# Attention by query blocks outside and head pairs inside, exponentials as the stationary operand, twelve output tiles inside it

## What was changed

The loop order of attention is turned: block `P` is now query block `P // 4` and head pair `P % 4`, with keys and values of all four pairs kept. In the V product the exponentials become the weights (128x128) and V with one column of ones moves, 65 columns per product, eight products per step; a product of zeros clears the accumulators. The denominator is then one number per query, and VectorE divides and gates in query-major form; four transposes (`y`) bring the result back. From block 4 on, each block also makes one output tile of the query block before, with its norm and store; four tiles are left after the last block. Keys and queries of the first block move into the middle stage (`ak`, `aqn`, `aqr`), za is made token-major. In the front the last eight x tiles are normalised on GpSimd, and the order of the first two token blocks changes.

```diff
             def product(g):
                 P, a, s = g // 18, (g % 18) // 9, g % 9
-                hp = P // 4
+                hp = P % 4
...
+                if s == 0:
+                    eng.matmul(bank_of[4 + a][:, 0:264], lhsT=zero, rhs=finite, start=True, stop=False)
                 for k in range(2):
                     kt = 2 * s + k
-                    m = eng.matmul(ACC[a], lhsT=Vp[hp % 2][:, kt, 64 * a:64 * a + 128], rhs=PT[g % 3][:, k, :], start=(kt == 0),
-                                   stop=(kt == NT - 1))
+                    for t in range(4):
+                        m = eng.matmul(ACC[a][:, t, 0:65], lhsT=PT[g % 3][:, k, 128 * t:128 * t + 128], rhs=VA[:, kt, 2 * hp + a, 0:65],
+                                       start=False, stop=(kt == NT - 1 and t == 3))
                 m.then_inc(t_pv, 1)
...
             def end(j):
-                eng.tensor_copy(out=rden[r, :], in_=ACC[a][64 - 64 * a:128 - 64 * a, :]).then_inc(v_end, 1)
-                eng.tensor_tensor(out=Oz[r, :], in0=ACC[a][r, :], in1=ycatT[r, hp, qs], op=ALU.mult).then_inc(v_end, 1)
-
-            def divide(P):
-                e.wait_ge(v_end, 5 * P + 4)
-                eng.reciprocal(out=rden[:], in_=rden[:]).then_inc(v_end, 1)
+                eng.reciprocal(out=rd[:, a, :], in_=ACC[a][:, :, 64:65].rearrange("p t o -> p (t o)")).then_inc(v_end, 1)
...
+                for t in range(4):
+                    m = eng.scalar_tensor_tensor(out=Ot[:, t, 64 * a:64 * a + 64], in0=ACC[a][:, t, 0:64], scalar=rd[:, a, t:t + 1],
+                                                 in1=ycatT[:, hp, q0 + t * 128 + 64 * a:q0 + t * 128 + 64 * a + 64], op0=ALU.mult, op1=ALU.mult)
+                m.then_inc(v_end, 1)
...
+KV_AT = (1, 3, 5, 6, 8, 10, 12, 13, 14, 16)
+OUT_AT = {0: (4,), 1: (5,), 2: (6,), 3: (7,), 4: (0,), 5: (1, 2), 6: (3,)}
 for g in range(18 * 16 + 2):
     P, r = g // 18, g % 18
...
+        if r == 4 and P >= 1:
+            add("y", P - 1)
+        if r in (7, 9) and P < 15:
+            add("qn" if r == 7 else "qr", P + 1)
+        if P < 3 and r in KV_AT:
+            i = KV_AT.index(r)
+            add("k" if i < 5 else "v", P + 1, i % 5)
...
+        if P >= 4:
+            for hf in range(2):
+                for k in OUT_AT.get(r - 9 * hf, ()):
+                    steps.append(("op", (P - 4, hf, k)))
+            if r in (8, 17):
+                steps.append(("oadd", (P - 4, r // 17)))
+        if P >= 5:
+            for at, what in ((0, "ostat"), (1, "ors"), (2, "odev"), (6, "ofin")):
+                if r == at:
+                    steps.append((what, P - 5))
...
+for lt in (2, 3):
+    for hf in range(2):
+        steps.append(("tail", (lt, hf, (4, 5, 6, 7, 0, 1, 2, 3))))
...
-            for lt in range(16):
-                output(lt)
+                elif what == "op":
+                    j, hf, k = n
...
+                    m = output(j, OUT, hf, (k,))
+                    if k == 3:
+                        m.then_inc(t_o, 1)
...
+    first = [("ak", b, 0) for b in range(5)] + [("aqn", 1, 0), ("aqr", 1, 0)]
+    for i, task in enumerate(first):
+        projC.insert(17 + 3 * i, task)
     projs = projA + projB + projC
...
             eng.memset(Vtm[:, :, :, 128:130], 1.0).then_inc(p_set, 1)
-            e.wait_ge(v_xn, 12)
+            eng.memset(mhalf[:], -0.5).then_inc(p_xrs, 1)
+
+            def normalise(i):
...
+                for t in range(2):
+                    ti = 2 * i + t
+                    eng.tensor_scalar(out=xn[ti % 4], in0=xt[ti % 6], scalar1=nm[:, ti:ti + 1], scalar2=stats[:, ti, 1:2],
+                                      op0=ALU.add, op1=ALU.mult).then_inc(p_xn, 1)
+
+            normalise(5)
             eng.dma_start(out=WBa[:, :, 0:416], in_=win_v[:, :, 0:416]).then_inc(d_wba, 16)
-            e.wait_ge(v_xn, NT)
+            for i in range(6, 9):
+                normalise(i)
...
-            for j in range(5):
+            project(0)
+            project(1)
+            conv(0)
+            tokens("v", 0)
+            transposes(3)
+            gates(0)
+            tokens("k", 0)
+            transposes(4)
+            for j in range(2, 5):
                 project(j)
```

More of the change, by code:

```diff
@@ L111, in build_nc @@
     rope2 = sb("rope2", [128, T_LAT])
+    Q0 = [sb("Q0%d" % a, [128, 512], BF16) for a in range(2)]
     sm = ExitStack()
@@ L163, in build_nc @@
             groups += [("v", j - 1, f) for f in range(ntile(j - 1))]
-        if j >= 2:
-            groups.append(("g", j - 2, 0))
-            groups += [("k", j - 2, f) for f in range(ntile(j - 2))]
+        if j == 1 or j >= 3:
+            i = 0 if j == 1 else j - 2
+            groups.append(("g", i, 0))
+            groups += [("k", i, f) for f in range(ntile(i))]
     groups += [("gate", 0, 0), ("g", 4, 0)] + [("k", 4, f) for f in range(4)]
@@ L208, in _ @@
             for i in range(6, NT):
-                e.wait_ge(v_xn, i - 5)
+                if i < 16:
+                    e.wait_ge(v_xn, i - 5)
+                else:
+                    e.wait_ge(p_xn, i - 15)
                 load(i)
@@ L261, in transposes @@
             def transposes(i):
-                e.wait_ge(v_xn, 2 * i + 2)
+                if i < 5:
+                    e.wait_ge(v_xn, 2 * i + 2)
+                else:
+                    e.wait_ge(p_xn, 2 * i - 8)
                 e.wait_ge(a_uT, i - 1)
@@ L280, in project @@
                     m.then_inc(t_ring, 1)
-                    if f < 2 and 1 <= j < 4:
-                        transposes(2 * j + 1 + f)
+                    if f in (1, 3) and 2 <= j < 4:
+                        transposes(2 * j + 1 + f // 2)
             def conv(j):
@@ L527, in _, with x_feature, v_tokens @@
             modulate(1)
[L528 to L533, removed]
+            def x_feature(j, f):
+                t0, N, c0 = xcols(j)
+                bk = done("x", j, f)
+                eng.tensor_copy(out=xmT[:, f, c0:c0 + N], in_=bk[:, 0:N]).then_inc(v_ring, 1)
+            def v_tokens(j):
+                t0, N, c0 = xcols(j)
+                for f in range(1, ntile(j), 2):
+                    bk = done("v", j, f)
+                    eng.tensor_copy(out=Vtm[:, t0 // 128 + f, :, 0:128], in_=bk.rearrange("p (h n) -> p h n", n=128)).then_inc(v_ring, 1)
@@ new lines, in gate_rows, with k_tokens @@
+            def gate_rows(j):
+                t0, N, c0 = xcols(j)
+                bk = done("g", j, 0)
+                eng.tensor_tensor(out=gts[:, t0 // 128:(t0 + N) // 128, :],
+                                  in0=bk[:, 0:N // 8].rearrange("p (t n) -> p t n", n=16),
+                                  in1=bgb[:].unsqueeze(1).to_broadcast([128, N // 128, 16]), op=ALU.add).then_inc(v_ring, 1)
+            def k_tokens(j):
+                t0, N, c0 = xcols(j)
+                for f in range(1, ntile(j), 2):
+                    bk = done("k", j, f)
+                    eng.tensor_copy(out=Ktm[:, t0 // 128 + f, :, :].rearrange("p h n -> p (h n)"), in_=bk.bitcast(BF16)[:, 0:512]).then_inc(v_ring, 1)
@@ L534, in _ @@
+            x_feature(0, 1)
+            x_feature(0, 3)
+            x_feature(1, 1)
+            statistics(3)
+            statistics(4)
+            x_feature(1, 3)
+            normalise(3)
+            normalise(4)
+            v_tokens(0)
+            gate_rows(0)
+            k_tokens(0)
+            statistics(5)
+            modulate(2)
+            statistics(6)
+            for j in range(2, 7):
                 for f in (1, 3):
                     if j < 5:
-                        t0, N, c0 = xcols(j)
@@ L537, in _ @@
-                        bk = done("x", j, f)
-                        eng.tensor_copy(out=xmT[:, f, c0:c0 + N], in_=bk[:, 0:N]).then_inc(v_ring, 1)
+                        x_feature(j, f)
                     if j < 3:
[L540 to L545, removed]
+                        statistics(7 + f // 2)
@@ L550, in _ @@
                                       op=ALU.add).then_inc(v_ring, 1)
[L551 to L559, removed]
+                if j >= 3:
+                    gate_rows(j - 2)
+                    k_tokens(j - 2)
     sm2.close()
@@ L608, in build_nc @@
     for kind, b, f in projs:
-        w = "v" if kind == "kr" else "a"
-        np_[w] += 1
-        pfree.append((w, np_[w]))
+        mine = ("a", "v") if kind == "ak" else ("v",) if kind in ("kr", "aqn", "aqr") else ("a",)
+        for w in mine:
+            np_[w] += 1
+        pfree.append((mine[-1], np_[mine[-1]]) if kind != "ak" else ("av", (np_["a"], np_["v"])))
     pno = {k: g for g, k in enumerate(projs)}
@@ L1058, in fold @@
-    def fold(t, j):
-        return t.rearrange("p (a n) -> p a n", n=128 if j in (0, 6, 8) else 256)
-    ACC = [bank_of[4], bank_of[5]]
-    AUX = [bank_of[6], bank_of[7]]
+    st6o = sbx(sa, "st6o", [128, 4, 6])
+    mvo = [sbx(sa, "mvo%d" % i, [128, 2]) for i in range(2)]
+    mvt = [sbx(sa, "mvt%d" % i, [128, 4]) for i in range(4)]
```

(171 more changed lines are left out.)

583 lines of the change are left out of this document (286 added, 297 removed).

## What the kernel has to compute

```python
def hybrid_layer(...):                     # per batch element: 2048 latent tokens, 256 context tokens
    # adaLN-modulated input, one projection whose columns feed two head groups
    (qn, qr, kn, kr, v), (xc, q, k, vm, gf, gb), (z_a, o_m, z_m) = stream_tensors(h * (1 + scale) + shift, *weights)
    ...                                    # the same for the context tokens
    att = block_attention(qn, qr, cat(kn_c, kn), cat(kr_c, kr), cat(v_c, v))   # 8 heads, 64+32 dims, 2304 keys
    ...                                    # bidirectional mLSTM, 4 heads of 128: h_f, h_b
    hb = layer_norm_per_head(sigmoid(o_m) * (h_f + h_b)) * mh_g + skip * xc
    y = cat(att * silu(z_a), hb * silu(z_m)) @ w_out                           # 1024 x 1024
    return layer_norm(ALPHA * h + gate * y) * ln_g + ln_b                      # h = layer_norm(x) * g + b

def one_block(qn_i, qr_i):                 # softmax over the keys, no mask
    s = qn_i @ kn.T + qr_i @ kr.T
    return softmax(s * scale) @ v
```

## Where the time went without the edit

| what | value |
|---|---|
| median of 3 runs (lowest, highest) | 699.19 us (695.12, 739.94) |
| profiled execution, its own time | 694.15 us |
| its span on the slowest core | 692.6 us |
| busy TensorE / its weight loads | 599.7 / 290.8 us |
| busy VectorE / ScalarE / GpSimd | 474.5 / 475.9 / 322.2 us |
| granted TensorE clock, mean of a core | 0.949 to 0.964 |

### Profiler output for the unedited kernel

The page is one execution under the profiler, slowest core; times in us unless marked ns, Lnnn a source line. Parts: engine busy times, 40 slices in busy tenths (PEclk is TensorE's granted clock), DMA queues, the critical chain, the costliest instruction groups (busy, mean ns, idle before and its releaser), DMA issues.

```text
span 692.6 us, 12750 instructions; the slowest of 8 cores (687.5 to 692.6 us)
## 1 busy us (share of the span) xinstructions
PE 599.7 (87%) x3735; PEld 290.8 (42%) x3735; DVE 474.5 (69%) x1114; ACT 475.9 (69%) x725; POOL 322.2 (47%) x339
## 2 busy tenths in 40 slices
PE   0344889886889999996999999999999999999994
PEld 0332444643445555552444434443444333334441
DVE  2747854336886567776388768876887666657887
ACT  1211574644666466564899999999999999984554
POOL 5000000042445422214155565656777777756997
PEclk9956899879999999997899999999999999999998
DMA  8997634050009340006790021001101111001333
GB/s 179 190 145 231 161 54 72 2 93 1 0 1 165 23 62 1 1 2 50 101 220 2 1 92 32 1 1 64 37 24 32 61 62 32 0 1 62 123 152 151
DMA packets 32754, 46.47 MB, mean 67 GB/s; under 512 B 9232, under 2 KB 23568, under 8 KB 32496
## 3 DMA queue, kind: packets, MB, share of 16 engines
q1 hardware_dynamic: 16816, 31.52, 16.3%
q0 software_dynamic: 15872, 14.14, 14.6%
HBM read 50.37 MB, written 8.39 MB: 85 GB/s over the span
## 4 chain that ended last, share of the span: by engine, by line
PE 50%; ACT 1%; issue 1%; DVE 1%; DVEq 0%; ACTq 0%
PE pair L1354 20%; PE pair L1370 18%; PE pair L1394 7%; PE pair L1338 2%; ACT PT L1427 1%; PE pair L1392 1%; PE pair L1329 1%; PE pair L1324 1%; PE pair L1319 1%; DVEq L1141 0%; DVE st6o L1571 0%; DVE Q L1495 0%; ACT Vp L1138 0%; DVE qnT L1556 0%; ACT qnT L1457 0%
## 5 line engine op out<-in xcount | busy, mean ns | idle before, releaser
L1427 ACT ACTIVATE PT<-pair 128x1024 bf16<-128x1024 f32 x288 | 277.5, 1021 | 15.1 <-PE pair L1354 12.6
L1370 PE MATMUL pair<-PT,Vp 128*128 128x512 bf16 x576 | 171.5, 379 | 0.3 <-ACT PT L1427 0.3
L1354 PE MATMUL pair<-Q,Kh 128*128 128x512 bf16 x288 | 87.1, 385 | 2.6 <-DVE Q L1495 2.2
L1354 PE MATMUL pair<-Q,Kn 128*128 128x512 bf16 x288 | 85.4, 377 | 0.5 <-ACT PT L1427 0.2
L1370 PEld LDWEIGHTS pair<-PT,Vp 128*128 128x128 bf16 x576 | 55.7, 97 | 70.0 <-issue 2.7
L892 ACT ACTIVATE Cs<-Cst,Et 128x129 bf16<-128x129 f32 x128 | 41.1, 394 | 49.6 <-DVE Cst L979 49.6
L696 POOL TENSOR_TENSOR Vw<-Vtm,wt 128x516 bf16<-128x516 bf16 x36 | 38.0, 1059 | 68.3 <-PE pair L820 67.3
L1394 PE MATMUL pair<-wout,ycatT 128*128 128x512 bf16 x256 | 60.5, 379 | 0.0
L785 PE MATMUL pair<-uT,WBb 128*128 128x512 bf16 x256 | 60.4, 379 | 0.0
L278 PE MATMUL pair<-uT,rope 128*128 128x512 bf16 (+1 forms) x160 | 38.4, 401 | 14.1 <-ACT xmT L429 9.2
L1517 DVE RECIPROCAL rden<-rden 128x512 f32<-128x512 f32 x15 | 50.1, 3342 | 0.0
(11 more groups left out here) (242 smaller groups left out, 1156.3 us busy)
## 6 DMA issues: line engine op xcount, KB each, us to landing
extra<-x SPq DMA_DIRECT2D x8, 512.0 KB, 8.0
ycatT<-w_ada POOLq DMA_DIRECT2D x4, 1024.0 KB, 28.4
out<-rope SPq DMA_DIRECT2D x8, 512.0 KB, 2.7
uT<-x SPq DMA_DIRECT2D x7, 512.0 KB, 4.4
out<-qnT SPq DMA_DIRECT2D x7, 512.0 KB, 2.6
Kh<-x SPq DMA_DIRECT2D x6, 512.0 KB, 10.5
qnT<-x SPq DMA_DIRECT2D x4, 512.0 KB, 6.0
WBb<-w_in POOLq DMA_DIRECT2D x2, 1024.0 KB, 9.5
```

The source lines that it names most:

```text
L1354: m = eng.matmul(SC[g % 2][:, 512 * k:512 * k + 512], lhsT=Kp[hp % 2][a][:, kt * 128:kt * 128 + 128], rhs=Qp[P % 2][a][:], start=True, sto ...
L1370: m = eng.matmul(ACC[a], lhsT=Vp[hp % 2][:, kt, 64 * a:64 * a + 128], rhs=PT[g % 3][:, k, :], start=(kt == 0), stop=(kt == NT - 1))
L1427: eng.activation(out=PT[n % 3][:].rearrange("p k t -> p (k t)"), in_=SC[n % 2][:], func=AF.Exp, scale=ATT_SCALE).then_inc(a_exp, 1)
```

## A guess before measuring

ScalarE's exponentials were taken to pace attention, TensorE fitting under them. From 696 us, 42 (tail) + 7 (seam) + 4 (front) - 3 (first blocks) = 50 us less gave 646 us, 80% range 630 to 668.

## On the chip

The kernel needs nearly the same time, 0.5% more.

The changed kernel took 698.76 us (median of 18 runs, 696.35 to 725.63) against 695.15 us for the kernel before in the same rounds (median of 18): ratio 1.005, 95% interval 1.0029 to 1.0071. The longest run, 725.63 us, in which two cores ran at a clock of 0.88, is not in the ratio. The profiled execution's slowest core is core 5 in both kernels, 692.6 us before and 696.9 us after, so the two traces are compared core by core there.

| core 5, us | before | after | difference |
|---|---|---|---|
| front, to the first product of the middle stage | 137.8 | 132.0 | -5.8 |
| middle stage, to the first exponential of attention | 191.0 | 192.0 | +1.0 |
| attention, first exponential to the end of the last | 290.5 | 343.5 | +53.0 |
| tail, last exponential to the end | 73.3 | 29.4 | -43.9 |
| sum | 692.6 | 696.9 | +4.3 |

The account below looks back on a forecast made before the run.

Parts of the forecast that it names:

- attention: Attention, first to last exponential: length kept, give or take, with 3 us added for the first blocks.
- tail: After attention: 4 of 16 output tiles stay, about 30 us instead of 72, so minus 42.
- seam: Stretch where TensorE worked 9.24 of 15 us at clock 0.56: about 7 us back, first keys and queries made earlier.
- front: Front of the kernel: of TensorE's 9.21 us wait there, 4 us counted as gained.
- Attention keeps its length, give or take: Attention blocks: TensorE's 16.9 us of work per block stays under the 17.5 us of the exponentials.
- The first blocks: Start of attention, K and V of all head pairs made and VectorE crowded: 3 us added.
- The turned product: V product in attention: 65 columns with a fresh 128x128 weight take about 28 ns, a step 0.65 us.
- strongest counter-case: Attention: weight loads of about 97 ns show in full, step 1.21 us, total near 780 us; chance of slower 0.03.

## Afterwards

### Why the prediction was wrong

The forecast was 646 us, 50 us less than before; the kernel took 698.76 us, 0.5% more. Its sum had four terms (attention, tail, seam, front); the one for attention failed, and a price in the middle stage was missing.

- **The step that failed, and the main cause.** "Attention keeps its length, give or take" with 3 us added for the first blocks: it grew by 53.0 us (290.5 to 343.5 on core 5). The step compared TensorE's work per block, 16.9 us, with ScalarE's 17.5 and put GpSimd and VectorE at nothing. The twelve tiles inside attention bring their sums and norms, and more residual work than stood there before, into the streams of these two engines, which run in program order and wait for each other. With the twelve tiles left out, attention took 295.5 us and the kernel 647.0: the tiles cost 48 us inside attention, a little more than the 43.9 us they saved behind it.
- **Not TensorE's room.** With 12 of a tile's 16 products left out attention stayed at 343.4 us: the budget that was compared did not decide. It was close, all the same: with both hold-ups below taken away TensorE was busy 116.0 of 120 us, and a block took 18.9 us in place of the 17.5 of the exponentials. Whether TensorE sets this rest is open.
- **Two hold-ups.** First, the copy of the next block's query projection stood on VectorE behind a tile's last norm step, which waits for GpSimd's inverse root; TensorE, with one bank of its accumulator memory left for such products, waited about 1.8 us for it per block and ScalarE up to 2.5. Second, from block 8 on GpSimd spent 10 to 11 us of a block of some 23 us on the residuals of two tiles, ahead of the inverse root of the mLSTM's norm; VectorE waited for that root, and behind VectorE's step stood the addition that gives TensorE the bank of the output tile back. With the residual arithmetic of all tiles cut to one column in 256 attention fell to 323.1 us; with the norm step moved behind the copy it fell only to 341.8; with both to 306.0. The gains do not add up, 1.7 and 20.4 us alone and 37.5 together, since TensorE, let through at the first, waited at the second.
- **The first blocks**, where all keys and values are made, cost some 7 us where the forecast had 3: even without tiles three blocks took 18.9, 20.8 and 20.8 us against 17.9 later.
- **The tail** was right: forecast 42 us less, measured 43.9 (73.3 to 29.4).
- **The turned product** was right: forecast 28 ns for a fresh 128x128 weight and 65 columns, measured eight in 0.24 us on the chain, 30 ns. The strongest counter-case, that the weight loads would show in full and the total would reach 780 us, did not come about. "TensorE: Matmul & The Clock Gate" of the Trainium skill, section on weight-path modes, says that a load of 128 weights that are not fp32 goes by a fast path, measured at about twice the plain rate. The trace agrees that such a load is short, as four loads with 2 columns each passed in 0.10 us; no run here has the plain rate to compare it with.
- **Front and seam** were forecast at 11 us together and gave 4.8 on core 5 (4.3 to 9.7 on the four cores read). The two terms themselves came: the front 5.8 us less on core 5 (0.9 to 7.1), and from the last group of the mLSTM's projections to the first exponential 4.3 us in place of 12.9. But the middle stage up to that group, which took over the first keys and queries, grew by 9.7 us on core 5 (5.4 to 9.7), and the sum had put this at nothing. That the keys and queries are the reason was not tested.

The way to slower that was named was the wrong one. The one that came, waits of in-order engines on each other, could be seen before. The window below is from the kernel before, in late blocks of attention (length, then busy time of TensorE, its weight loads, VectorE, ScalarE and GpSimd):

```profile
540.00:600.00 60.00, 59.92 (x270) 22.49 (x269) 39.27 (x87) 58.38 (x62) 47.53 (x46) 1.00 0.13 45
```

GpSimd was busy 47.5 of 60 us, about 14 us of a block of 17.8, half of it already residuals (scale and multiply, 7.1 us per block); most of the rest was waits for VectorE, 1.3 to 1.6 us at two places of a block and 0.7 at a third. In the changed kernel it was busy 105.9 of 135 us, the same share, about 18 us of a block of 22.9. The forecast had read only the window of 420 to 480 us, where GpSimd had 36.2 of 60, and did not count it. Work added to a stream that others wait on is not paid out of such idle time.

### What to carry to other kernels

When work is moved under an engine that sets the pace, add up every engine that it uses per block, and then read the order: for each step that the pacing engine's feeder waits for, what stands ahead of it in its engine's stream, and for whom does that wait. Idle time of GpSimd that is made of waits for VectorE is not free to be filled ahead of something VectorE waits for. And take hold-ups away in pairs: here one edit alone gave 1.7 us of attention, the other 20.4, both together 37.5.

### What the runs showed of the hardware

VectorE and GpSimd slowed each other. In the changed kernel the last norm step takes 1.50 us where it starts beside a GpSimd multiplication, and 0.75 us for the same shape right behind it; GpSimd's 128x512 scaling next in its stream takes 1.71 us where its twin takes 0.76. VectorE's timeline and then GpSimd's, of two such places:

```profile
563.00 1.50 DVE L1720 SCALAR_TENSOR_TENSOR rope<-rope,mvo,uT 128x512 f32<-128x512 f32 x1 [2.02 <-POOL mvo L1451]
564.42 0.75 DVE L1720 SCALAR_TENSOR_TENSOR qnT<-qnT,mvo,uT 128x512 f32<-128x512 f32 x1
```

```profile
562.80 1.16 POOL L1404 TENSOR_TENSOR ycatT<-uT 128x512 bf16<-128x512 f32 x1
...
454.03 1.71 POOL L1419 TENSOR_SCALAR rope<-rope,rsa,nmr 128x512 f32<-128x512 f32 x1
455.72 0.76 POOL L1419 TENSOR_SCALAR qnT<-qnT,rsa,nmr 128x512 f32<-128x512 f32 x1
```

With the norm step moved and the residual cut, all 24 of these steps take 0.72 to 0.75 us on core 5. GpSimd's first scaling of 128x128 in a block (L1388), which runs there beside the tile's first norm step, still takes up to 1.30 us, and at most 0.37 with the tiles left out. "SBUF — State Buffer" of the Trainium skill, section "SBUF: two separate sides", says that a VectorE operation with two SBUF inputs and a GpSimd operation that reads SBUF take one port pair in turn, each for a whole instruction; the rows agree. No run changed the collisions alone, so their share of the 53 us is open.

TensorE's clock fell as well: the granted clock was 0.95 between 510 and 645 us in the changed kernel, and after one of TensorE's waits for VectorE, 2.14 us long, a pair of scores took 0.85 us where it takes 0.43 otherwise, which is the lower of the two clock levels, 1.2 in place of 2.4 GHz. With the norm step moved and the residual cut it was 1.00 from 480 to 600 us. What this added to the 53 us was not measured by itself. Chain of the changed kernel:

```profile
656.11 0.61 DVE uT L1702
...
658.87 0.85 PE pair L1512 x2
```
